# A ring of weights divided as seven raw and three rounded buffers, with remainders two slots ahead

## The edit

A raw buffer more and a buffer of rounded weights fewer, in the same space; remainders are made two slots ahead in place of three, and in the experts three in place of four.

```diff
-RAWS = 6
-DEPTH = 4
+RAWS = 7
+DEPTH = 3
...
-AHEAD = 3
+AHEAD = 2
 STREAM = SLOTS + DEPTH
```

## The program it belongs to

```python
def swiglu(x, w_gu, w_down):
    g, u = jnp.split(x @ w_gu, 2, axis=-1)
    return (jax.nn.silu(g) * u) @ w_down

def moe_ffn(x, router, w_gu, w_down):
    ...
    for e in range(N_EXPERTS):
        y = y + combine[:, e:e + 1] * swiglu(xt, w_gu[e], w_down[e])
    return y.reshape(B, S, D)

def second_block(x, ...):
    for i in range(DEPTH):
        ...
            h = pool_mixer(x, pool_w[j], pool_scale[j])
        ...
            h = nsa_mixer(x, nsa_w_in[j], ...)
        x = layer_norm(ALPHA * x + h, ln_g[i, 0], ln_b[i, 0])
        if i % 2 == 0:
            f = swiglu(x, ffn_w_gu[j], ffn_w_down[j])
        else:
            f = moe_ffn(x, moe_router[j], moe_w_gu[j], moe_w_down[j])
        x = layer_norm(ALPHA * x + f, ln_g[i, 1], ln_b[i, 1])
    return x
```

## The kernel as it stood

| what | value |
|---|---|
| time, median of 3 | 2509.06 us |
| time of the profiled execution | 2510.95 us |
| its span | 2509.0 us |
| PE busy | 2419.1 us (96%) |
| PEld busy | 2308.8 us (92%) |
| DVE busy | 1887.7 us (75%) |
| ACT busy | 1359.5 us (54%) |
| DMA, mean over the span | 222 GB/s |
| DMA in the experts (1750 to 2000 us) | 341 GB/s |
| granted TensorE clock, mean | 0.988 |

### Profiler output for the unedited kernel

The page is one execution under the profiler, slowest core; times in us unless marked ns, Lnnn a source line. Parts: engine busy times, 40 slices in busy tenths (PEclk is TensorE's granted clock), DMA queues, the critical chain, the costliest instruction groups (busy, mean ns, idle before and its releaser), DMA issues.

```text
span 2509.0 us, 43797 instructions
## 1 busy us (share of the span) xinstructions
PE 2419.1 (96%) x18302; PEld 2308.8 (92%) x18302; DVE 1887.7 (75%) x2272; ACT 1359.5 (54%) x1532; POOL 2.4 (0%) x8
## 2 busy tenths in 40 slices
PE   7799999999999999999998899999999999999998
PEld 6689999999999999899996799999999999999997
DVE  6666596888565969654566588888888888888886
ACT  4446333454444333433426367777676667676765
POOL 0000000000000000000000000000000000000000
PEclk9999999999999999999999999999999999999999
DMA  5124344532333455355331179988999999888995
GB/s 224 72 101 142 126 180 176 192 135 101 122 144 130 169 184 185 147 184 185 136 121 39 68 264 357 345 341 341 340 343 338 343 342 340 340 343 339 345 340 217
DMA packets 77279, 557.23 MB, mean 222 GB/s; under 512 B 8608, under 2 KB 8736, under 8 KB 10144
## 3 DMA queue, kind: packets, MB, share of 16 engines
q1 hardware_dynamic: 75888, 547.45, 58.7%
q10 hardware_dynamic: 1008, 6.49, 0.7%
q0 software_dynamic: 192, 0.52, 0.1%
HBM read 552.86 MB, written 1.05 MB: 221 GB/s over the span
## 4 chain that ended last, share of the span: by engine, by line
PE 90%; ACT 4%; DVE 4%; issue 2%; DMA 1%; SPq 0%; DVEq 0%; ACTq 0%
PE ps L890 13%; PE ps L892 13%; PE ps L891 13%; PE ps L1451 12%; PE ps L1453 12%; PE ps L1452 12%; PE ps L970 2%; PE ps L1001 2%; PE ps L1491 1%; PE ps L1445 1%; ACT whi L510 1%; PE ps L897 1%; PE ps L1248 1%; PE ps L1111 1%; PE ps L1079 1%
## 5 line engine op out<-in xcount | busy, mean ns | idle before, releaser
L1577 DVE TENSOR_TENSOR wlo<-raw,whi 128x2048 fp32r<-128x2048 f32 x519 | 1185.9, 2290 | 316.7 <-ACT whi L510 259.4
L510 ACT ACTIVATE whi<-raw 128x2048 fp32r<-128x2048 f32 x519 | 993.8, 1915 | 528.7 <-PE ps L892 375.1
L890 PE MATMUL ps<-hh,whi 128*128 128x256 f32 x2080 | 596.7, 287 | 9.6 <-DVE hl L1645 7.1
L891 PE MATMUL ps<-hl,whi 128*128 128x256 f32 x2080 | 591.7, 284 | 0.0
L892 PE MATMUL ps<-hh,wlo 128*128 128x256 f32 x2080 | 591.6, 284 | 0.0
L1451 PE MATMUL ps<-whi,hh 128*128 128x256 f32 x1792 | 523.3, 292 | 3.6 <-DVE work L2263 3.6
L1453 PE MATMUL ps<-wlo,hh 128*128 128x256 f32 x1792 | 507.9, 283 | 0.0
L1452 PE MATMUL ps<-whi,hl 128*128 128x256 f32 x1792 | 507.6, 283 | 0.0
L890 PEld LDWEIGHTS ps<-hh,whi 128*128 128x128 f32 x2080 | 402.7, 194 | 12.3 <-DVE hl L1645 8.5
L891 PEld LDWEIGHTS ps<-hl,whi 128*128 128x128 f32 x2080 | 402.7, 194 | 0.3
L892 PEld LDWEIGHTS ps<-hh,wlo 128*128 128x128 f32 x2080 | 402.4, 193 | 0.0
(11 more groups left out here) (332 smaller groups left out, 2771.0 us busy)
## 6 DMA issues: line engine op xcount, KB each, us to landing
raw<-stream SPq DMA_DIRECT2D x519, 1024.0 KB, 4.9
work<-w_in ACTq DMA_DIRECT2D x1, 2240.0 KB, 8.6
stage<-stage_consts ACTq DMA_DIRECT2D x4, 512.0 KB, 4.7
work<-mem_in ACTq DMA_DIRECT2D x2, 1024.0 KB, 4.9
x<-x_in SPq DMA_DIRECT2D x1, 1024.0 KB, 4.8
out<-x SPq DMA_DIRECT2D x4, 256.0 KB, 2.3
const<-consts SPq DMA_DIRECT2D x1, 548.5 KB, 5.8
work<-work POOLq DMA_DIRECT2D x4, 128.0 KB, 2.6
```

Of the source, the lines that this page charges most:

```text
L510: nc.scalar.activation(whi[hi_at(g, odd)][:, :], raw[g % RAWS][:, :], ACT.Copy).then_inc(hi_ready, 1)
L890: mm(out_ap, hi_w, hi_x, start=start, stop=False, **kw)
L891: mm(out_ap, hi_w, lo_x, start=False, stop=False, **kw)
L1577: V.tensor_tensor(wlo[g % RAWS][:, :], raw[g % RAWS][:, :], whi[hi_at(g, odd)][:, :].bitcast(F32), ALU.subtract).then_inc(lo_ready[g % RAW ...
```

## On the chip

The edit cost 0.65% of the run time.

The changed kernel takes 2526.89 us, the median of four runs (2521.79 to 2527.19), beside 2510.18 us (2503.76 to 2512.97) before, now also of four runs. The ratio is 1.0065, with a 95% interval of 1.0042 to 1.0089: slower, by 16.7 us between the medians. The profiled execution took 2521.79 us (span 2519.8 us), 10.8 us more than the profiled one of before.

The account below looks back on a forecast made before the run. The prediction took TensorE, busy 96% of the span, as the bound. Losses of 8 us (convolutional feed-forwards), 5 (experts) and 3 (attention and recurrence), less 2.5 won at the start, gave 13 us: 2522 us, between 2510 and 2538.

Parts of the forecast that it names:

- The seventh raw buffer has nothing to shorten: Whole kernel: TensorE is busy 96% of the span and no listed wait is for a load, so the buffer gains nothing.
- The convolutional feed-forwards, forecast at 8 us: Gate slots: VectorE's lag outruns two slots of lead, so TensorE falls to its pace; 4 us a layer, two layers.
- the forecast 0.25: Convolutional feed-forward: VectorE's 6.05 us a gate slot against TensorE's 5.8 us leaves it 0.25 us behind each slot.
- 0.7 us to spare: Convolutional feed-forward: the remainder for slot s + 2 was to end 0.7 us before TensorE wants it.
- three slots of each row go free: Convolutional feed-forward: only after some three slots does TensorE fall to VectorE's pace, losing 11 x 0.25 + 5 x 0.25 us a layer.
- The experts, forecast at 0.7 us in seven of them, 5 us: After the next expert's gather: remainder ready at 1707.5 us for a slot starting about 1706.9; 0.7 us lost, seven times.
- Attention and recurrence, estimated at 3 us: Where VectorE's other work stands between remainders: estimated loss of 3 us more.
- The start, forecast at 2.5 us won: Kernel start: one rounding fewer stands ahead of the first norm, winning 2.5 us.
- The strongest way to the other side: VectorE's lead at phase starts covers its lag, experts' remainders come in time: 2507 us; within 0.3% got chance 0.22.

## Review

### Why the prediction was right

The main cause: the change takes one slot of lead from VectorE's remainders and gives nothing for it, because TensorE never waited for a load. In three places where VectorE runs late TensorE now stops for a remainder, 17.5 us by the two traces (4.4 + 4.4 in the two convolutional feed-forwards, 1.1 in the recurrence, 7.6 in the experts); the start gives 2.3 us back. That makes 15.2 us, and the medians differ by 16.7 us. The forecast sum of 13 us is nearer to it than its terms are, by luck in part: the experts were put 2.6 us too low, attention and recurrence 1.9 us too high.

**The seventh raw buffer has nothing to shorten: right.** With six raw buffers put back and all else changed the kernel took 2523.3 us, ratio 1.0052 (1.0035 to 1.0069), beside 1.0065 (1.0042 to 1.0089) for the whole change, with the same stops.

**The convolutional feed-forwards, forecast at 8 us: right in mechanism, 8.8 us.** The step was that VectorE's period of 6.05 us a gate slot is longer than TensorE's, and that two slots of lead hold only a few slots of the lag. After the change eight slots of TensorE take 48.38 us, 6.05 each, where they took 46.08, 5.76 each. With two of VectorE's operations a slot left out TensorE is back at 46.08 us for eight slots. With the lead outside the experts alone shortened, and both rings as before, the same 8.8 us are lost, in a kernel of 2520.5 us. The lag of a slot was 0.29 us and not the forecast 0.25, since 84.70 us over 701 matmuls makes a slot of 5.80 us and the starts themselves show 5.76. The stops were 28 of 0.29 us and four shorter ones, where 32 of 0.25 were forecast. One step did not hold: a remainder that ends at 327.0 us in the trace before was given 0.7 us to spare, because the end of TensorE's slot was taken from VectorE's own row at 322.00. TensorE's timeline before has the first matmuls of the two slots in question earlier:
```profile
321.22 0.28 PE L890 MATMUL ps<-hh,whi 128*128 128x256 f32 x1
...
326.98 0.28 PE L890 MATMUL ps<-hh,whi 128*128 128x256 f32 x1
```
So nothing was to spare at that place, the fifth gate slot of its row, and the stops begin there. That the forecast let three slots of each row go free, where four did, is near by luck.

**The experts, forecast at 0.7 us in seven of them, 5 us: right in mechanism, too small.** They cost 1.1 us each, 7.6 us. The mis-sized term is the time at which TensorE wants the slot. The prediction took it from the start of ScalarE's next rounding, 1706.89 us, which TensorE's finished slot sets free. TensorE's own timeline before has the first matmul of that slot earlier, at the second of these rows:
```profile
1706.40 0.39 PE L1453 MATMUL ps<-wlo,ahi 128*128 128x512 f32 x1
1706.63 0.39 PE L1451 MATMUL ps<-whi,ahi 128*128 128x512 f32 x1
```
From 1706.63 to the remainder's end at about 1707.5 are 0.9 us, and the slot's first steps are slower after a stop (0.34 us to the second matmul in place of 0.23). The two operations on the next expert's tokens are the cause: put ahead of the remainder, into 4.06 us in which VectorE waits anyway, they leave no stop in the experts, and the kernel takes 2516.8 us.

**Attention and recurrence, estimated at 3 us: 1.1 us.** The 3 us were worked out from no row. There is one stop, of 0.9 us idle, early in the recurrence's input projection, where VectorE clears a buffer for 2.62 us ahead of the remainder. Attention shows none.

**The start, forecast at 2.5 us won: 2.3 us** in the first matmul behind the first norm's factor (24.48 to 22.20 us), because ScalarE there takes its sine and the norm after three roundings, not four.

**The strongest way to the other side** named in the forecast had the lead at the phases' starts cover VectorE's lag and the experts' remainders come in time. Both failed: a lead of two slots covered only the first four gate slots of each row, and the remainder after the gather came late in all seven experts.

The waits of the matmuls alone would have told of less than half. They list 6.7 us for remainders, of 17.5 us, and nothing in the feed-forwards, whose 8.8 us appear as busy time or as gaps too short to list: busy PE rose from 2419.1 to 2425.5 us for the same 18,302 matmuls. The waits of the weight loads list 16.4 us, 28 of their 36 waits in the feed-forwards, and before the change none for a remainder. The Trainium skill's page Perfetto Trace Analysis (Tensor Engine Instruction) says that the end of a matmul in a profile is estimated, from its size and a delay, and not observed; the trace agrees, with 0.28 us shown for matmuls that follow each other at 0.12 us.

### What to carry to other kernels

A buffer on the side that nobody waits for was worth nothing here, while a slot of lead looks free as long as no wait shows it; before taking it away, compare the periods of the two engines in each stage, since the slower one's lag accumulates, slot by slot, until it has used up the lead. Look also for single pieces of work that stand in the consumer's way once in a while, and put them where that engine idles. To measure the loss, set the starts of the same matmuls in both traces against each other, and read the waits of the weight loads beside those of the matmuls: small stops between pipelined matmuls were listed there and not among the matmuls' own waits.

### What was not expected of the hardware

Runs of one kernel differ by about 10 us, as much as most terms of this sum, and the time goes with the mean granted clock. With VectorE's two operations on the gathered tokens put ahead of the remainder, a run at 0.987 took 2522.3 us and one at 0.991 took 2512.1 us. In the two profiled executions the clock helped the changed kernel. Its first matmuls of weights follow each other at 0.12 us, at a granted clock of 1.00; those of before took 0.21 us, at 0.50 (26.3 to 29.6 us). Near the end a step of 0.43 us before, at 0.50, is 0.21 us after, at 1.00. These are the lower and the higher of TensorE's two clock levels (1.2 and 2.4 GHz). By matmul starts the first gives 1.2 us, the second 2.6 us, and a stretch at the lower level from 1013 us that was 6.8 us long before and 3.4 us after gives 0.8 us, so the traces differ by 10.8 us and not by the 15.2 us of the stops and the start. At the start this is not the change's doing: with the gathered tokens ahead of the remainder, and the same three roundings first, the clock stood at 0.50 there (23.9 to 30.0 us).
